# Reloading spilled keys in four parts and spacing memory rows behind weight loads in an eight-core encoder layer

## The diff under test

The reload of the keys goes from one transfer of 2 MB behind the weight unit mem 5 to four of 512 KB, one for each pair of heads, behind the weight units mem 6, mem 7 and the first two of the output projection. The two memory-row reloads leave the place in front of weight unit g 3 (the loads come in the order g 2, g 3, mem 0, mem 1, mem 2), together with their wait for unit g 11, and stand behind mem 0 and mem 1. The two gain rows spread over 128 partitions (gB and negdist, 512 KB each) go behind all of these, in front of the value reload. Consumers wait for the new counts.

```diff
+N_KEYS = N_WO - 2
@@
-                elif n == AT["g", 2]:
-                    sp.wait_ge(unit_done, AT["g", 11] + 1)
-                    sp.wait_ge(m_rows, 16)
-                    for t in range(2):
-                        sp.dma_start(M0[t], m_dram[:, t * D:(t + 1) * D].rearrange("p (a c) -> p a c", a=4)).then_inc(m_rows, 16)
+                elif n in (AT["mem", 0], AT["mem", 1]):
+                    t = UNITS[n][1]
+                    if t == 0:
+                        sp.wait_ge(unit_done, AT["g", 11] + 1)
+                        sp.wait_ge(m_rows, 16)
+                    sp.dma_start(M0[t], m_dram[:, t * D:(t + 1) * D].rearrange("p (a c) -> p a c", a=4)).then_inc(m_rows, 16)
@@
-            sp.wait_ge(masked, 1)
-            sp.dma_start(gB[:, :], g_xattn[0:1, :].to_broadcast([P, D])).then_inc(g_in, 16)
-            sp.dma_start(negdist[:, :], g_ffn[0:1, :].to_broadcast([P, D])).then_inc(row_in, 16)
 
             sp.wait_ge(m_tr, 4)
             sp.wait_ge(d_out, 32)
             for n in range(N_MEMORY + RING, N_WO + RING):
                 load(n)
-                if n == N_MEMORY + 5:
-                    sp.dma_start(kD2[:, :, :].rearrange("p a t -> p (a t)"), kd_dram[:, :]).then_inc(d_in, 16)
-
+                if N_KEYS <= n < N_KEYS + 4:
+                    a = n - N_KEYS
+                    sp.dma_start(kD2[:, a, :], kd_dram[:, a * SEQ:(a + 1) * SEQ]).then_inc(d_in, 16)
+
+            sp.wait_ge(masked, 1)
+            sp.dma_start(gB[:, :], g_xattn[0:1, :].to_broadcast([P, D])).then_inc(g_in, 16)
+            sp.dma_start(negdist[:, :], g_ffn[0:1, :].to_broadcast([P, D])).then_inc(row_in, 16)
+            sp.wait_ge(d_in, 64)
             sp.wait_ge(unit_done, AT["mem", 7] + 1)
-            sp.wait_ge(d_in, 16)
             sp.dma_start(vD2[:, :, :].rearrange("p t c -> p (t c)"), vd_dram[:, :]).then_inc(d_in, 16)
@@ first sparse logits
-                    pe.wait_ge(d_in, 16)
+                    pe.wait_ge(d_in, 64)
@@ first sparse values
-                    pe.wait_ge(d_in, 32)
+                    pe.wait_ge(d_in, 80)
```

## What the kernel has to compute

```
h = rms_norm(x, g_mix)
proj = h @ w_in                                  # gated DeltaNet q,k,v,z,b,a; sparse q,k,v; indexer q,k,w
y_a = gated_deltanet(...)                        # conv, decay, chunked triangular solves, state over 16 chunks
y_b = indexed_sparse_attention(q, k, v, ...)     # 8 heads of 64; top 256 keys, QK-norm, softmax, values
x = x + concat([y_a, y_b]) @ w_out
h = rms_norm(x, g_xattn)
m = rms_norm(mem, g_mem)                         # 256 memory tokens of 1024
x = x + memory_cross_attention(h, m, ...)        # keys and values are m @ w_xkv
h = rms_norm(x, g_ffn)
x = x + (silu(gate) * up) @ w_down
```

## Where the time went without the edit

| | before |
|---|---|
| time, median of 3 | 582.1 us |
| profiled execution, time | 582.77 us |
| its span, slowest core (core 1) | 581.1 us |
| spans of the cores | 573.6 (core 7) to 581.1 us (core 1) |
| TensorE matmul busy | 552.2 us, 95% of the span |
| VectorE, ScalarE busy | 388.0 us (67%), 346.5 us (60%) |
| DMA over the span | 86.19 MB, mean 148 GB/s |
| TensorE idle put down to "issue" before its sparse and solve matmuls (L1168), cores 0, 1, 3, 5, 7 | 1.4, 2.9, 2.2, 1.9, 0.5 us |
| the same before weight products (L923), cores 0, 1, 5, 7 | 0.2, 2.5, 2.9, 1.8 us |
| stretch 285 to 300 us, core 1: PE busy, granted clock, DMA share | 11.73 of 15 us, 0.89, 0.78 |
| stretch 330 to 345 us, core 1: the same | 12.74 of 15 us, 1.00, 0.60 |

### Its profile

The page is one execution under the profiler, slowest core; times in us unless marked ns, Lnnn a source line. Parts: engine busy times, 40 slices in busy tenths (PEclk is TensorE's granted clock), DMA queues, the critical chain, the costliest instruction groups (busy, mean ns, idle before and its releaser), DMA issues.

```text
span 581.1 us, 13456 instructions; the slowest of 8 cores (573.6 to 581.1 us)
## 1 busy us (share of the span) xinstructions
PE 552.2 (95%) x5742; PEld 453.0 (78%) x5742; DVE 388.0 (67%) x617; ACT 346.5 (60%) x543; POOL 57.9 (10%) x118
## 2 busy tenths in 40 slices
PE   8899999999999999999977989989999999999997
PEld 6798797689998888777777767756767778888885
DVE  4972727793234666977769635664556868999994
ACT  5862666567987778333464222233347859888782
POOL 3077000000002000710000001012110000000000
PEclk9999999999999999999989999998999999999999
DMA  7942411018438112221450832030082997999980
GB/s 230 312 136 78 143 37 37 1 37 254 146 109 254 36 38 74 73 74 38 104 191 3 248 118 76 18 131 1 2 289 74 295 359 267 305 340 337 310 322 36
DMA packets 22971, 86.19 MB, mean 148 GB/s; under 512 B 2764, under 2 KB 3839, under 8 KB 22272
## 3 DMA queue, kind: packets, MB, share of 16 engines
q1 hardware_dynamic: 22912, 85.34, 45.7%
HBM read 79.56 MB, written 5.77 MB: 147 GB/s over the span
## 4 chain that ended last, share of the span: by engine, by line
PE 79%; DVE 9%; ACT 5%; issue 4%; DMA 2%; SPq 0%; ACTq 0%; DVEq 0%
PE ps L923 20%; PE ps L925 19%; PE ps L924 19%; PE ps L1168 3%; PE ps L1306 3%; PE ps L1065 2%; PE ps L1271 2%; DMA X<-xw 2%; ACT WS L1518 2%; DVE xn L1870 1%; PE ps L1331 1%; PE ps L1107 1%; PE ps L1248 1%; PE ps L1262 1%; PE ps L1319 1%
## 5 line engine op out<-in xcount | busy, mean ns | idle before, releaser
L1847 DVE TENSOR_TENSOR WS<-WR,WS 128x1024 fp32r<-128x1024 f32 (+1 forms) x127 | 152.4, 1225 | 70.5 <-ACT WS L1518 66.3
L1518 ACT ACTIVATE WS<-WR 128x1024 fp32r<-128x1024 f32 (+1 forms) x127 | 132.2, 1054 | 61.3 <-PE ps L925 55.3
L923 PE MATMUL ps<-WS,HS 128*128 128x256 f32 (+1 forms) x288 | 86.5, 300 | 1.2 <-ACT relu L1617 0.7
L925 PE MATMUL ps<-WS,HS 128*128 128x256 f32 (+1 forms) x288 | 84.9, 295 | 0.0
L924 PE MATMUL ps<-WS,HS 128*128 128x256 f32 (+1 forms) x288 | 84.8, 295 | 0.0
L923 PE MATMUL ps<-HS,WS 128*128 128x512 f32 (+2 forms) x176 | 68.5, 389 | 2.5 <-issue 2.5
L925 PE MATMUL ps<-HS,WS 128*128 128x512 f32 (+2 forms) x176 | 65.6, 373 | 0.0
L924 PE MATMUL ps<-HS,WS 128*128 128x512 f32 (+2 forms) x176 | 65.6, 373 | 0.0
L923 PEld LDWEIGHTS ps<-WS,HS 128*128 128x128 f32 x288 | 55.0, 191 | 4.0 <-DVE WS L1847 1.2
L925 PEld LDWEIGHTS ps<-WS,HS 128*128 128x128 f32 x288 | 55.0, 191 | 1.4
L924 PEld LDWEIGHTS ps<-WS,HS 128*128 128x128 f32 x288 | 55.1, 191 | 1.2
(11 more groups left out here) (352 smaller groups left out, 1032.4 us busy)
## 6 DMA issues: line engine op xcount, KB each, us to landing
WR<-weights SPq DMA_DIRECT2D x126, 512.0 KB, 9.8
X<-xw SPq DMA_DIRECT2D x8, 512.0 KB, 11.2
kd_spill<-kD SPq DMA_DIRECT2D x1, 2048.0 KB, 12.2
vd_spill<-vD SPq DMA_DIRECT2D x1, 2048.0 KB, 9.9
kD<-kd_spill SPq DMA_DIRECT2D x1, 2048.0 KB, 16.3
vD<-vd_spill SPq DMA_DIRECT2D x1, 2048.0 KB, 8.4
M_in<-mem SPq DMA_DIRECT2D x2, 512.0 KB, 6.1
mem_spill<-M_in SPq DMA_DIRECT2D x1, 1024.0 KB, 9.5
```

Source lines behind the costliest of these rows:

```text
L923: pe.matmul(acc, lhs[1], rhs[0], start=start, stop=False, skip_group_check=True)
L925: return pe.matmul(acc, lhs[0], rhs[0], start=False, stop=stop, skip_group_check=True)
L1518: return act.activation(dst, src, ACT.Copy, **kw)
L1847: dve.tensor_tensor(s[:, 1, 0:cols], WR[raw_slot(n)][:, 0:cols], s[:, 0, 0:cols].bitcast(F32), ALU.subtract).then_inc(lo_made, 1)
```

## Measured

Change in run time: +1.4%.

The changed kernel is slower: 590.8 us in the median (three runs, 589.4 to 593.6) against 582.7 us (four runs), and the ratio of its runs to those of the kernel before is 1.014 (95% interval 1.0108 to 1.0173), about 8.1 us.

A forecast was written before the change was run, and what follows sets the result against it. TensorE, busy 95% of the span, was taken as the bound; of 2.51 + 2.00 = 4.5 us of idle time at most, half, 2.3 us, was to go, giving 579.8 us, range 577.0 to 582.8.

The forecast's parts named there:

- What bounds the kernel, and that no data is awaited: Whole kernel: TensorE bounds it, busy 95% of the span; memory rows and keys are issued well before they are read.
- The mechanism of the idle time: TensorE idle 2.51 us before 293.85 and 2.00 us before 337.51: its own instructions coming late through the same DMA engines.
- the price looks small: New places of memory rows, keys and gain rows: all land before they are read, so no cost was counted.
- The expected gain: Stalls before 293.85 and 337.51 us on core 1: at most 4.5 us to win, half estimated, 2.3 us.
- The clock: Between 285 and 300 us, at 0.89 after the idle time: may give back some tenths.
- The way named for a slower end: 330 to 357 us: four key parts load the engines, instructions late at three or four places, 1 us each; 584.5 us; slower 0.08.

## Afterwards

### Why the prediction was wrong

I had forecast 579.8 us, 0.5 per cent faster, with a range from 577.0 to 582.8 us. The kernel took 590.8 us against 582.7 us before, 1.4 per cent slower. In the mean of the cores PE's unexplained idle time rose from 3.2 to 10.5 us.

- **What bounds the kernel, and that no data is awaited: right.** PE is busy 94% of the span after as well, and no matmul of the changed kernel waits for the memory rows, the keys or the gain rows.
- **The mechanism of the idle time: right.** I had read PE's idle times that nothing explains as its own instructions coming late through busy DMA engines. On core 0 of the changed kernel PE stops within a group of 64 small matmuls for 5.59 us (363.8 to 369.4) while 413 data packets and no instruction block pass. The Trainium skill, "Runtime: NRT & Kernel Launch", section "Instruction fetch mechanics", says that instructions come in 16 KiB blocks over a DMA queue of the sequencer itself; the trace agrees, with 45 packets of 16 KB. The same section says that the cost of crossing a block is mostly hidden. Outside the bursts it is; in them the trace has stops of 2 to 6 us. What holds a block back is open. By "DMA: Bandwidth & Descriptors" of the Trainium skill, section "Queues, rings and completion order", a DMA engine takes turns between its queues packet by packet, where a packet is a bundle of typically 9 to 17 descriptors and at most 64. In those 7.8 us about 26 packets of the profile passed on each of the 16 DMA engines (an estimate, 413 over 16), and no run shows whether the profile counts such bundles or single descriptors, nor when the block was asked for, so the rule can't be tested here.
- **The failed step: "the price looks small", which put the cost of the new places at nothing.** I costed each moved transfer by the slack of its readers (keys and memory rows land long before they are read, gain rows are read only after the projection) and never by what its bytes do to the instruction blocks at the new place. That is the step that turned the sign. The change takes 1 MB of gain rows out of a crowded stretch near 295 us, where PE fetches a block every 5 to 7 us (core 0 of the kernel before: 292.4, 299.6, 305.0), and puts it at 358 us into the densest part of the triangular solves, with a block about every 4 us (357.3, 361.0, 365.1). It moves 2 MB of keys likewise, from 321 us to 331 to 352 us. Where I had a gain of 2.3 us and no cost, the runs show a loss of 8.1 us.
- **The main cause, measured.** The two gain rows: with them alone put back to their old place the changed kernel is 1.0034 times the kernel before instead of 1.0140, and with them alone moved the kernel before becomes 1.0088 times as long. They hold up PE's next instruction block. The stop that they make near 367 us is 4.2 us long in the mean of the cores, 0.3 us with them put back, and 1.2 us with one of the two taken out of the burst.
- **The second cause.** The keys: with them alone put back the ratio is 1.0070. Cutting them in parts costs nothing: with the four parts at the old place, and the gain rows behind the values, the kernel took 598.4 us beside 598.8 us of the kernel before on that chip, and the idle time near 340 us was 1.3 us, as before, instead of 3.1. It is the later place that costs.
- **The expected gain did not come.** I had hoped that the 4.5 us of idle time near 294 and 337 us on core 1 would halve. In the mean of the cores these stops grew, from 1.7 and 1.3 us to 3.2 and 3.1. Taking the gain rows out of the first stretch could do little for its stop: on core 1 of the kernel before they are issued at 295.2 us, behind the matmul at 293.85 that ends the stop, and on every other core with such a stop they come after it too. With them back in that stretch the changed kernel has 3.6 us there instead of 3.2. It is the memory rows at their new place that lengthen it, as putting them back shortened it to 2.0 us; that gave no time (ratio 1.0144), as the later stops grew.
- **The clock: the sign wrong.** I had expected some tenths back. PE's matmuls took 5.1 us longer in the mean of the cores (555.1 us against 549.9), half of what the mean span grew by. With the gain rows put back they took 550.1 us, the old value. The Trainium skill, "TensorE: Matmul & The Clock Gate", section "Part 1: The HAM clock gate", has the clock depend on how busy PE has been, with 1.2 and 2.4 GHz as its levels; the rows agree: on core 0 the stretch with the 5.59 us stop has a granted clock of 0.77 against 1.00 without the stop. A part of the price is a second fall between 390 and 420 us on four of the eight cores, whose matmuls took 557.3 to 559.0 us against 550.4 to 553.1 on the others; one core of the kernel before has that fall too, and its cause is open.
- **The way named for a slower end was the one that came, at a third of its size.** It spoke of late instructions at three or four places, 1 us each, 584.5 us in all, and blamed the key parts. There were three places on most cores, of about 2 to 6 us each, the longest that of the gain rows, and the clock came on top.

### What to carry to other kernels

A bulk transfer that nobody waits for still costs where the tensor engine runs through many small instructions: before moving one, look at how often that engine needs an instruction block at the new place (here 4 us apart in the solves, 10 us or more behind them), not only at the slack of the readers. An idle time put down to "issue" that cuts a group of equal instructions, always in front of the same one, was the mark of a late block here. Such stops can be paid a second time through the clock: in the mean of the cores the matmuls took 5.1 us longer, on single cores between 0.4 and 9 us more than the mean of before.

### What the runs showed of the hardware that was not expected

With a burst of 1.5 MB, PE's next instruction block started 9.0 us after the last one, and PE had less than that in hand in the solves: it stopped 5.8 us after the last block had begun to arrive (358.0 to 363.8 us on core 0). In that time it ran 206 matmuls, with their weight loads about 1.6 blocks of 255 instructions. The stop isn't proportional to the bytes: 512 KB less took 3.0 of its 4.2 us away.

Idle time and clock cost about the same in the profiled execution: 4.8 us more idle and 5.1 us longer matmuls in the mean of the cores. The clock also fell a second time, some 25 us after it had come back (0.79 from 390 to 405 us on core 0), which no run here explains.
